# Feed-forward tiles: products grouped by the weight's part instead of paired

### Which function is being tuned?

```python
# first block
gate, val = jnp.split(x @ w_up, 2, axis=-1)
gate = sum(conv_w[k] * gp[:, k:k + L] for k in range(CONV_W)) + conv_b
out = (jax.nn.silu(gate) * val) @ w_down
# second block, for each of two layers
u = hin @ mlp_w_up[l]
conv = ...                                # three taps over the tokens
gate, up = jnp.split(conv, 2, axis=-1)
y = (jax.nn.gelu(gate, approximate=True) * up) @ mlp_w_down[l]
```

### What does the change do?

`pair_step` is split into `pair_high` and `pair_low`. In the up tiles (of the first block those of the value half) and the down tiles, all high products of a tile are issued first and then all low ones. At the first two tiles of a down pass this holds for all chunks but the last, which stays a pair. The two up tiles that are joined at the start of the second block's feed-forward part keep their pairs. The first block's gate tiles are as before.

```diff
-                def pair_step(use, n, k, c, nk, pairs, cols):
+                def pair_high(use, n, k, pairs, cols):
                     both = bank(use)[:, :].rearrange("p (a t) -> p a t", a=2)
-                    pe.matmul(both, whi[:, slot(n), k * P:k * P + P], pairs[:, :, c, cols], start=(k == 0), stop=False, skip_group_check=True)
-                    return pe.matmul(bank(use)[:, 0:T2], wlo[:, slot(n), k * P:k * P + P], pairs[:, 0, c, cols], start=False,
+                    pe.matmul(both, whi[:, slot(n), k * P:k * P + P], pairs[:, :, k, cols], start=(k == 0), stop=False, skip_group_check=True)
+
+                def pair_low(use, n, k, nk, pairs, cols):
+                    return pe.matmul(bank(use)[:, 0:T2], wlo[:, slot(n), k * P:k * P + P], pairs[:, 0, k, cols], start=False,
                                      stop=(k == nk - 1), skip_group_check=True)
...
                         elif kind == "up":
                             pe.wait_ge(bank_free, u0 + use - 3)
                             for c in range(DC):
-                                m = pair_step(use, n, c, c, DC, xp2)
+                                pair_high(use, n, c, xp2)
+                            for c in range(DC):
+                                m = pair_low(use, n, c, DC, xp2)
                             m.then_inc(w_used, 1)
...
                                     for j in range(np_ - 1):
                                         if i == 0:
                                             pe.wait_ge(f_low, up_at[p] + j + 1)
-                                        pair_step(use + i, n + i, j, j, np_, fp2)
+                                        pair_high(use + i, n + i, j, fp2)
+                                    for j in range(np_ - 1):
+                                        pair_low(use + i, n + i, j, np_, fp2)
                                 pe.wait_ge(f_low, up_at[p] + np_)
                                 for i in range(2):
-                                    pair_step(use + i, n + i, np_ - 1, np_ - 1, np_, fp2).then_inc(w_used, 1)
+                                    pair_high(use + i, n + i, np_ - 1, fp2)
+                                    pair_low(use + i, n + i, np_ - 1, np_, fp2).then_inc(w_used, 1)
                             elif c >= 2:
                                 pe.wait_ge(bank_free, u0 + use - 3)
                                 for j in range(np_):
-                                    m = pair_step(use, n, j, j, np_, fp2)
+                                    pair_high(use, n, j, fp2)
+                                for j in range(np_):
+                                    m = pair_low(use, n, j, np_, fp2)
                                 m.then_inc(w_used, 1)
```

More of the change, by code:

```diff
@@ L1448, in _ @@
                         pe.wait_ge(bank_free, UB + use - 3)
[L1449 to L1454, removed]
+                        value = slice(TK - T2, TK)
+                        if k % 2:
+                            for c in range(DC):
+                                pair_high(use, n, c, xp1, value)
+                            for c in range(DC):
+                                m = pair_low(use, n, c, DC, xp1, value)
+                        else:
+                            for c in range(DC):
+                                if k == 0:
+                                    pe.wait_ge(x_low, c + 1)
                                 m = split_step(bank(use)[:, 0:TK], n, c * P, None, xp1[:, 0, c, :], xp1[:, 1, c, :], c == 0, c == DC - 1)
@@ L1470, in _ @@
                                     pe.wait_ge(f_low, up_at1[p] + j + 1)
-                                pair_step(use + i, n + i, j, j, np_, fp1, every)
+                                pair_high(use + i, n + i, j, fp1, every)
+                            for j in range(np_ - 1):
+                                pair_low(use + i, n + i, j, np_, fp1, every)
                         pe.wait_ge(f_low, up_at1[p] + np_)
                         for i in range(2):
-                            pair_step(use + i, n + i, np_ - 1, np_ - 1, np_, fp1, every).then_inc(w_used, 1)
+                            pair_high(use + i, n + i, np_ - 1, fp1, every)
+                            pair_low(use + i, n + i, np_ - 1, np_, fp1, every).then_inc(w_used, 1)
                     elif c >= 2:
@@ L1478, in _ @@
                         for j in range(np_):
-                            m = pair_step(use, n, j, j, np_, fp1, every)
+                            pair_high(use, n, j, fp1, every)
+                        for j in range(np_):
+                            m = pair_low(use, n, j, np_, fp1, every)
                         m.then_inc(w_used, 1)
@@ L1879, in sum_x, with pair_high, pair_low @@
                         pe.matmul(A[1][:, 0:T2], cst("ones", 128), sq_x[:, c % 8, :], start=(c == 0), stop=(c == DC - 1)).then_inc(x_summed, 1)
-                    def pair_step(use, n, k, c, nk, pairs):
+                    def pair_high(use, n, k, pairs):
                         both = bank(use)[:, :].rearrange("p (a t) -> p a t", a=2)
-                        pe.matmul(both, whi[:, slot(n), k * P:k * P + P], pairs[:, :, c, :], start=(k == 0), stop=False, skip_group_check=True)
-                        return pe.matmul(bank(use)[:, 0:T2], wlo[:, slot(n), k * P:k * P + P], pairs[:, 0, c, :], start=False,
+                        pe.matmul(both, whi[:, slot(n), k * P:k * P + P], pairs[:, :, k, :], start=(k == 0), stop=False, skip_group_check=True)
+                    def pair_low(use, n, k, nk, pairs):
+                        return pe.matmul(bank(use)[:, 0:T2], wlo[:, slot(n), k * P:k * P + P], pairs[:, 0, k, :], start=False,
                                          stop=(k == nk - 1), skip_group_check=True)
@@ L1908, in join @@
                                 else:
-                                    m = pair_step(use + i, n + i, c, c, DC, xp2)
+                                    pair_high(use + i, n + i, c, xp2)
+                                    m = pair_low(use + i, n + i, c, DC, xp2)
                                 if c == DC - 1:
```

### Where does the old version spend its time?

One profiled execution on the slowest core, in us unless ns is written; L12 is line 12 of the kernel. 1 busy time (PEld: TensorE's weight loads), 2 busy tenths in 40 slices (PEclk: granted clock), 3 DMA queues, 4 the chain that ended last, 5 costly groups with the idle time before them and its releaser, 6 DMA issues. The chain is left out here.

```text
span 3666.7 us, 56083 instructions
## 1 busy us (share of the span) xinstructions
PE 3567.5 (97%) x23128; PEld 3236.4 (88%) x23128; DVE 2438.1 (66%) x3618; ACT 1736.7 (47%) x2283; POOL 277.7 (8%) x316
## 2 busy tenths in 40 slices
PE   6988999999999999999999999999999999999998
PEld 6977989899998998998888888889999988888887
DVE  8765666566566676566766767765656677577676
ACT  4345344344444445445545535543544555454553
POOL 6640000000000220001000000021000100000000
PEclk9988999999999999999999999999999999999999
DMA  4221455555555454343555555545544355555554
GB/s 178 83 92 70 154 181 183 188 184 181 187 185 186 152 198 150 133 168 137 187 192 189 187 193 189 186 158 177 181 142 147 144 177 191 190 189 187 192 188 148
DMA packets 90942, 616.44 MB, mean 168 GB/s; under 512 B 10048, under 2 KB 12864, under 8 KB 33344
## 3 DMA queue, kind: packets, MB, share of 16 engines
q1 hardware_dynamic: 90688, 612.85, 46.9%
HBM read 610.72 MB, written 2.10 MB: 167 GB/s over the span
## 5 line engine op out<-in xcount | busy, mean ns | idle before, releaser
L2356 DVE TENSOR_TENSOR wlo<-raw,whi 128x2048 fp32r<-128x2048 f32 (+3 forms) x421 | 922.7, 2192 | 260.9 <-ACT whi L2168 254.4
L1883 PE MATMUL gemm<-x_pair,whi 128*128 128x512 f32 x2816 | 990.1, 396 | 14.2 <-DVE wlo L2356 9.1
L2168 ACT CAST whi<-raw 128x2048 fp32r<-128x2048 f32 (+3 forms) x422 | 767.6, 1821 | 286.7 <-DMA raw<-in_stream_dram 286.7
L1884 PE MATMUL gemm<-x_pair,wlo 128*128 128x256 f32 x2816 | 786.9, 279 | 0.0
L1883 PEld LDWEIGHTS gemm<-x_pair,whi 128*128 128x128 f32 x2816 | 530.2, 188 | 135.0 <-DVE wlo L2356 9.7
L1884 PEld LDWEIGHTS gemm<-x_pair,wlo 128*128 128x128 f32 x2816 | 533.1, 189 | 0.9
L1883 PE MATMUL gemm<-f_pair,whi 128*128 128x512 f32 x1408 | 491.1, 394 | 0.0
L1884 PE MATMUL gemm<-f_pair,wlo 128*128 128x256 f32 x1408 | 393.0, 279 | 0.0
L1567 DVE TENSOR_TENSOR wlo<-raw,whi 128x2048 fp32r<-128x2048 f32 (+2 forms) x149 | 330.2, 2216 | 83.4 <-ACT whi L1499 83.1
L1499 ACT CAST whi<-raw 128x2048 fp32r<-128x2048 f32 (+2 forms) x150 | 276.1, 1842 | 99.4 <-DMA raw<-in_stream_dram 99.3
L1883 PEld LDWEIGHTS gemm<-f_pair,whi 128*128 128x128 f32 x1408 | 263.9, 187 | 61.4 <-DVE wlo L2356 0.4
(11 more groups left out here) (526 smaller groups left out, 7118.9 us busy)
## 6 DMA issues: line engine op xcount, KB each, us to landing
raw<-in_stream_dram SPq DMA_DIRECT2D x446, 1024.0 KB, 4.8
raw<-in_stream_dram SPq DMA_DIRECT2D x96, 896.0 KB, 4.5
raw<-in_stream_dram SPq DMA_DIRECT2D x32, 768.0 KB, 4.1
raw<-in_stream_dram SPq DMA_DIRECT2D x16, 960.0 KB, 4.6
raw<-in_stream_dram SPq DMA_DIRECT2D x4, 952.0 KB, 4.7
xT<-in_hT_dram SPq DMA_DIRECT2D x4, 544.0 KB, 9.6
xT<-in_hT_dram SPq DMA_DIRECT2D x1, 2176.0 KB, 8.3
out_dram<-xT SPq DMA_DIRECT2D x3, 512.0 KB, 2.9
```

The source lines that it names most:

```text
L1883: pe.matmul(both, whi[:, slot(n), k * P:k * P + P], pairs[:, :, c, :], start=(k == 0), stop=False, skip_group_check=True)
L1884: return pe.matmul(bank(use)[:, 0:T2], wlo[:, slot(n), k * P:k * P + P], pairs[:, 0, c, :], start=False, stop=(k == nk - 1), skip_group_ch ...
L2168: act.copy(whi[:, slot(n), 0:wide], raw[:, slot(n), 0:wide]).then_inc(w_hi, 1)
L2356: dve.tensor_tensor(wlo[:, slot(n), 0:wide], raw[:, slot(n), 0:wide], whi[:, slot(n), 0:wide].bitcast(F32), ALU.subtract).then_inc(w_lo, 1)
```

### How long did it take before?

| what | value |
|---|---|
| time, median of 3 runs (lowest to highest) | 3679.35 us (3672.09 to 3680.82) |
| time of the profiled execution | 3668.45 us |
| its span, first to last instruction | 3666.7 us |
| TensorE (PE) busy | 3567.5 us, 97%, 23,128 products |
| weight loads (PEld) busy, beside the products | 3236.4 us, 88% |
| VectorE (DVE) busy | 2438.1 us, 66% |
| ScalarE (ACT) busy | 1736.7 us, 47% |
| DMA | 616.44 MB, 168 GB/s |
| mean granted TensorE clock | 0.983 |

### What happened to the run time?

Run time stayed within half a per cent, down by 0.34%.

The kernel takes 3668.66 us as the median of 17 launches (3660.83 to 3671.85). The kernel before, launched 17 times beside it, has a median of 3680.82 us; one disturbed launch of it, at 9111 us, is counted in that median and left out of the ratio. The ratio is 0.9966 with a 95% interval of 0.9954 to 0.9978, a gain of some 12 us.

The account below looks back on a forecast made before the run. The prediction took TensorE to bound the changed stages, with time won or lost only through product spacing. Regrouping about 5,518 pairs summed to 0 to +6 us, giving 3,681 us, range 3,668 to 3,697 us.

Parts of the forecast that it names:

- TensorE bounds these stages, and waits do not: Second block's feed-forward part: TensorE runs without a gap; kernel-wide, products wait for a weight's low part only 9.1 us.
- A pair costs 0.347 us today: Alternating 512- and 256-column products: a pair starts every 0.347 us, from 35 pairs in 12.14 us.
- A product costs its columns and a fixed part, whatever stands before it: TensorE products: order sets no price; loading next weights behind a 256-column product shows no extra price when many follow.
- Grouped products cost 0.348 us together: Projections' equal widths in a row: 512 columns every 0.228 us, 256 every 0.120 us, together within rounding today's pair.
- The signals, banks and slots come as before: Signals still follow a tile's last product, so ScalarE and VectorE get banks and weight slots when they did.
- The sum, 0 to +6 us on a base near 3,679: About 5,518 regrouped pairs; one nanosecond in each is 5.5 us, so the change adds 0 to +6 us.
- The way to slower: Grouped products at 0.230 and 0.120 us, some 3 ns more a pair, 17 us in all, ending near 3,696 us.

### Why was the prediction right or wrong?

The main cause of the gain: a 512- and a 256-column product issued alternately run at one of two spacings on this engine, 346.7 or 353.3 ns a pair, and the kernel before fell into the dearer one in one of its two second-block layers in the median launch. Some 1,820 pairs of a layer times 6.7 ns are 12 us, about the step from one group of launch times to the next. With all 512-column products of a tile ahead of all 256-column ones, both layers cost the same in each launch that was profiled: 228.7 and 119.5 ns on average, 348.2 together. Two profiled launches of the unchanged kernel show it: at 3668.45 us both layers had 1,155 high products in a stretch of 400 us, at 3679.0 us the second layer had 1,133. Its launches fall into heaps with medians of 3668.3, 3680.8 and 3692.0 us. With the second block alone regrouped the heaps were gone (3669.28 us, all ten launches within 9 us); with the first block alone regrouped they remained.

Point by point:

- *TensorE bounds these stages, and waits do not.* Right: the second block's products wait 9.2 us in two for a weight's low part, against 9.1 before, and in the kernel before the stretches of 400 us are busy throughout at full clock. The 9.1 us are not those of the whole kernel, though: the first block's pairs wait 2.2 us more for a low part, and products outside the changed stages 18.7.
- *A pair costs 0.347 us today.* Here the prediction failed. It read 35 pairs in 12 us of one launch and took them for the kernel's price. The 347 ns was the cheaper of two spacings, and its trace held the dearer one as well: three pairs took 1.06 us in the last down pass from 2361 us on, and the first block's pairs stood at 353. "A product costs its columns and a fixed part, whatever stands before it" holds for equal widths once settled (226.7 and 120 ns in the up tiles of the second block), not for alternating ones, nor for the first five wide products behind narrow ones (232 ns).
- *Grouped products cost 0.348 us together.* Right for the second block: 348.2 ns in both layers. In the first block's up tiles, between tiles of 258 columns, they cost 352.6. Against the launch that was profiled this is a loss of 1.5 ns a pair in most of the second block, and against the typical one a gain of 5 ns in one of its layers.
- *The signals, banks and slots come as before.* Nothing in the traces contradicts it.
- *The sum, 0 to +6 us on a base near 3,679.* The base and the price of a pair belonged to different launches. The median of 3679.35 us lies in the heap that fits one layer at 353 ns, while the rows came from a launch of 3668.45 us in which both layers stood at 347 up to their last down passes. The 11 us between them was in the table and was not asked about. With the dearer layer counted, an estimate from the measured spacings is 1,820 x (353.3 - 348.2) = 9 us of gain there, about 3 us of loss in the other layer, some 2 us of gain in the last down passes (360 pairs at 353 in the launch of 3668.45 us), and 3.7 us in the first block, which took 733.7 us from its first to its last regrouped product and takes 730.0. That is 12 us, as measured. The first block's part is seen in every trace, but the medians with and without it differ by 0.6 us only. The time of 3668.66 us still lies just inside the stated range of 3,668 to 3,697 us; that is luck, as the sum allowed no gain.
- *The way to slower*, 0.230 and 0.120 us for grouped products, did not come in the second block: they run at 0.2287 and 0.1195. In the first block's up tiles they take 0.2327 and 0.1199, but the pairs there had stood at 0.353 before.

The change shortens the median launch, not the best one: the kernel before at its best (median 3668.3 us of the lowest heap) is as fast as the kernel after (3668.66).

What starts and ends the dearer spacing is partly shown. In the launch of 3668.45 us it began in a tile that started 0.1 us late, because its weight's low part came late. A deliberate cut of one 256-column product into two of 128 columns switched it on and off: a layer that had been at 353 ns went on at 347 behind one such cut, with the same work on the other engines before and after. That speaks against load from the other engines as the cause of the spacing. Which spacing a cut left depended on where it fell: at 353 ns the pairs take 350, 361 and 349 ns in turn, and 58 cuts behind the second or third of these left 347, while two behind the first left 353. The same cuts with grouped products cost 0.09 us each and moved no spacing. Why alternating widths have two spacings inside TensorE, and why the layers of one launch start at the one and those of another at the other, no run here shows.

On a fixed part of a product: the Trainium skill (TensorE: Matmul & The Clock Gate, section "Back-to-back issue gap") gives 2.5 ns beside the columns for an isolated product at full clock. Here, in the second block, grouped products of 512 columns take 227 to 229 ns and those of 256 take 119.5, which is 13 to 16 ns over their columns at 2.4 GHz, in products that each load new weights; the measurement decides, and the 2.5 ns is not the price in this stream.

### What carries over to other kernels?

Where a kernel's launches fall into heaps, ask which heap the profiled one belongs to before a price is taken from it: compare the profiled execution's own time with the median. Read a spacing in several stages and as products per long stretch, since 347 and 353 ns look alike in single rows. An order of products with the same spacing in every launch can be worth more than one whose best case is slightly faster but which depends on how the engine was last held up.

### What did the runs show of the hardware that was not expected?

Alternating products of 512 and 256 columns, each with its own weights, settle into a repeating pattern in which three pairs take 1.04 us or 1.06 us, at full clock, and keep it for hundreds of microseconds. An extra of about 0.1 us, such as a cut product, moved TensorE from either to the other, and its place in the pattern decided where to. A product of 256 columns cut into two of 128 takes about 0.1 us more: the second half starts 0.06 us behind the first, the next product 0.11 us behind that, and the one after that 0.05 us later than behind a whole product. A change of width has a price too: in the grouped up tiles of the second block the first five products of 512 columns behind those of 256 start 232 ns apart, the next ten 226.7. Settled products of both widths, 226.7 and 120 ns, cost together what the cheaper pair costs.
